# First-stage projections in rounded parts with weight loads in halves; the convolution's transitions and last norm by halves

## What was changed

In the first stage the weights and the mixed inputs of the four projections are split into f32r parts, and each float32 matmul becomes three f32r matmuls of the same shape. ScalarE rounds the weights of a projection (128 x 1024) and VectorE subtracts to get the remainder, both a step ahead of use; the mixed inputs are made by VectorE in units of 128 x 512, rounded by ScalarE and subtracted by GpSimd, with one buffer, in the last two steps of a pass. Weights are loaded in halves at eight points of the step, tokens in four pieces. In the convolution stage the output projection starts block by block, its first weights and those of the next half are prepared earlier, the last norm is done for each half of the tokens, most of it beside the output projection, and one reciprocal moves behind the first weights.

```diff
-        lerps = sb("lerps", [P, 2, 4, ND, PASS])
-        lerp = [{n: lerps[:, b, i, :, :] for i, n in enumerate("rkvg")} for b in range(2)]
-        wt = sb("wt", [P, 4, ND, P])
+        lerpR, lerpL = ({n: sb(f"lerp{x}_{n}", [P, ND, PASS], F32R) for n in "krgv"} for x in "RL")
+        wR, wL = ({n: sb(f"w{x}_{n}", [P, ND, P], F32R) for n in "krgv"} for x in "RL")
+        tmp = [sb(f"tmp{i}", [P, 2, PASS]) for i in range(3)]
+        wt = {n: sb(f"wt_{n}", [P, ND, P]) for n in "krgv"}
...
-        xx = [sb(f"xx{i}", [P, PASS]) for i in range(2)]
+        xx = xtok[:, :, :].rearrange("p a b -> p (a b)").rearrange("p (c n) -> p c n", n=PASS)
...
+        LERPS = "krgv"
+        MU = {"r": 0, "k": 2, "v": 3, "g": 5}
+        W_IN = {"r": 0, "k": 1, "v": 2, "g": 3}
+        UNITS = len(LERPS) * ND // 2
+
+        def unit(ps, name, i):
+
+            return ps * UNITS + LERPS.index(name) * (ND // 2) + i
+
+        def free(name, ps):
+
+            return {"k": ("pk", ps * NF), "r": ("prk", ps * NF + 1), "g": ("pg", ps * NF + 1), "v": ("pv", ps * NF + 1)}[name]
...
-                def load_x(ps):
+                def load_x(ps, i):
                     if ps:
-                        sp.wait_ge(s["xT"], ps * ND // 2)
-                    sp.dma_start(xtok[:, :, :], x_tok[ps]).then_inc(s["xtok"], 16)
-
-                load_x(0)
+                        sp.wait_ge(s["tmp"], ps * UNITS)
+                    b, t = i // 2, slice(i % 2 * HALF, (i % 2 + 1) * HALF)
+                    sp.dma_start(xtok[:, b, t], x_tok[ps][:, b, t]).then_inc(s["xtok"], 16)
+
+                for i in range(4):
+                    load_x(0, i)
...
+                    def half(name, i):
+                        ks = slice(i * (ND // 2), (i + 1) * (ND // 2))
+                        sp.dma_start(wt[name][:, ks, :], w_in[W_IN[name]][:, ks, cols]).then_inc(s["w" + name], 16)
+
+
+                    if m:
+                        sp.wait_ge(s["wL"], (m - 1) * len(LERPS) + 1)
+                    half("k", 0)
                     if m >= 3:
-                        store(m - 3)
-                    if m % NF == 3 and m // NF + 1 < NPS:
-                        load_x(m // NF + 1)
-                    sp.wait_ge(s["pg"], m + 1)
-                    sp.dma_start(wt[:, 3, :, :], w_in[3][:, :, cols]).then_inc(s["wg"], 16)
-                    sp.wait_ge(s["pv"], m + 1)
-                    sp.dma_start(wt[:, 2, :, :], w_in[2][:, :, cols]).then_inc(s["wv"], 16)
-
-                for n in range(STEPS - 3, STEPS):
+                        sp.wait_ge(s["pG"], m - 2)
+                    half("k", 1)
+                    if m:
+                        sp.wait_ge(s["wL"], (m - 1) * len(LERPS) + 2)
+                    if m >= 3:
+                        sp.wait_ge(s["py"], m - 1)
+                    half("r", 0)
...
-                def project(o, j, src, lo, hi):
+                def project(o, m, name, lo, hi):
+
+                    if lo == 0:
+                        pe.wait_ge(s["wL"], m * len(LERPS) + LERPS.index(name) + 1)
+                    if m % NF == 0:
+                        pe.wait_ge(s["lo"], unit(m // NF, name, (hi + 1) // 2 - 1) + 1)
                     for c in range(lo, hi):
-                        r = mm(o, wt[:, j, c, :], src[:, c, :], start=(c == 0), stop=(c == ND - 1))
+                        mm(o, wR[name][:, c, :], lerpR[name][:, c, :], start=(c == 0), stop=False)
+                        mm(o, wR[name][:, c, :], lerpL[name][:, c, :], start=False, stop=False)
+                        r = mm(o, wL[name][:, c, :], lerpR[name][:, c, :], start=False, stop=(c == ND - 1))
                     return r
...
+                def round_weights(m, names=LERPS):
+                    for name in names:
+                        act.wait_ge(s["w" + name], 32 * (m + 1))
+                        sem, count = free(name, 0)
+                        act.wait_ge(s[sem], count + m)
+                        a(wR[name][:, :, :], wt[name][:, :, :], ACT.Copy).then_inc(s["wR"], 1)
+
+                def round_lerp(ps, name, i):
+                    n = unit(ps, name, i)
+                    act.wait_ge(s["tmp"], n + 1)
+                    sem, count = free(name, ps)
+                    act.wait_ge(s[sem], count)
+                    a(lerpR[name][:, 2 * i:2 * i + 2, :], tmp[n % 3][:, :, :], ACT.Copy).then_inc(s["hi"], 1)
...
+                    lerps(15, ("r", 2), ("r", 3), ("g", 0))
...
                         decays(m, e)
+                    lerps(15, ("g", 1), ("g", 2), ("g", 3))
                     act.wait_ge(s["pE8"], ready)
                     copy(iv["E2"], 2, "E8")
                     if m is not None:
                         keys(m, e)
+                        if m + 1 < STEPS:
+                            round_weights(m + 1, "k")
...
                         bonus(m, e)
+                        if m + 1 < STEPS:
+                            round_weights(m + 1, "r")
                         gate(m, e)
+                    lerps(14, ("k", 0), ("k", 1), ("k", 2))
+                    lerps(15, ("v", 0), ("v", 1), ("v", 2), ("v", 3))
                     act.wait_ge(s["pP12"], ready)
                     copy_two(pr12, 4, "P12", scale=-1.0)
-                    prep, at = prepared(n)
+                    lerps(14, ("k", 3), ("r", 0), ("r", 1))
...
+                        if m + 1 < STEPS:
+                            round_weights(m + 1, "g")
                         vals(m, e)
+                        if m + 1 < STEPS:
+                            round_weights(m + 1, "v")
...
+                def low(l, x, rounded):
+
+                    return nc.gpsimd.tensor_tensor(l, x, rounded.bitcast(F32), ALU.subtract)
...
+                def low_lerp(ps, name, i):
+                    n = unit(ps, name, i)
+                    pool.wait_ge(s["hi"], n + 1)
+                    pair_of = slice(2 * i, 2 * i + 2)
+                    low(lerpL[name][:, pair_of, :], tmp[n % 3][:, :, :], lerpR[name][:, pair_of, :]).then_inc(s["lo"], 1)
+
                 def shift(ps, c):
-                    n = ps * ND + c
-                    pool.wait_ge(s["hTe"], n + 1)
-                    if n >= 2:
-                        pool.wait_ge(s["lerps"], n - 1)
-                    nc.gpsimd.tensor_tensor(xx[c % 2][:, :], hT[:, c, 0:PASS], hT[:, c, 1:PASS + 1], ALU.subtract).then_inc(s["xx"], 1)
+                    pool.wait_ge(s["hTe"], ps * ND + c + 1)
+                    pool.wait_ge(s["xT"], (ps + 1) * (ND // 2))
+                    nc.gpsimd.tensor_tensor(xx[:, c, :], hT[:, c, 0:PASS], hT[:, c, 1:PASS + 1], ALU.subtract).then_inc(s["xx"], 1)
...
+                    if prep and at == 14:
+                        for name, i in (("k", 0), ("k", 1), ("k", 2), ("k", 3), ("r", 0), ("r", 1)):
+                            low_lerp(prep, name, i)
+                    if prep and at == 15:
+                        for name, i in (("r", 2), ("r", 3), ("g", 0), ("g", 1), ("g", 2), ("g", 3)):
+                            low_lerp(prep, name, i)
+                        for i in range(ND // 2):
+                            low_lerp(prep, "v", i)
                     if m is not None:
                         bonus(m, pair[1 - par])
+                        if prep and at == 13:
+                            for c in range(ND):
+                                shift(prep, c)
...
-                def lerped(ps, c):
-                    v.wait_ge(s["xx"], ps * ND + c + 1)
-                    if ps >= 2:
-                        v.wait_ge(s["pv"], (ps - 1) * NF + 1)
-                    for name, j in (("r", 0), ("k", 2), ("v", 3), ("g", 5)):
-                        o = stt(lerp[ps % 2][name][:, c, :], xx[c % 2][:, :], dcols[:, 1 + j, c:c + 1], hT[:, c, 1:PASS + 1], ALU.mult, ALU.add)
-                    o.then_inc(s["lerps"], 1)
+                def lerped(ps, *units):
+                    for name, i in units:
+                        n = unit(ps, name, i)
+                        v.wait_ge(s["xx"], ps * ND + 2 * i + 2)
+                        if n >= 3:
+                            v.wait_ge(s["lo"], n - 2)
+                        for c in (2 * i, 2 * i + 1):
+                            mu = dcols[:, 1 + MU[name], c:c + 1]
+                            o = stt(tmp[n % 3][:, c % 2, :], xx[:, c, :], mu, hT[:, c, 1:PASS + 1], ALU.mult, ALU.add)
+                        o.then_inc(s["tmp"], 1)
+
+                def low_weights(m, names):
+                    for name in names:
+                        v.wait_ge(s["wR"], m * len(LERPS) + LERPS.index(name) + 1)
+                        tt(wL[name][:, :, :], wt[name][:, :, :], wR[name][:, :, :].bitcast(F32), ALU.subtract).then_inc(s["wL"], 1)
...
                     if m is not None:
                         columns(m, e2, m % NF)
+                        low_weights(m, "gv")
+                    if prep and at == 15:
+                        lerped(prep, ("g", 1), ("g", 2), ("g", 3))
```

(197 more changed lines are left out.)

38 lines of the change are left out of this document (14 added, 24 removed).

## What the kernel has to compute

```python
def rwkv7_time_mix(h, v_first, mu, w_in, ...):
    xx = token_shift(h) - h
    lerp = lambda j: h + xx * mu[j]
    xr, xw, xk, xv, xa, xg = (lerp(j) for j in range(N_LERP))
    r = xr @ w_in[0]
    k = xk @ w_in[1]
    v = xv @ w_in[2]
    g = xg @ w_in[3]
    ...
    y = wkv7_scan(rh, heads(decay), kh, vh, kk, kk * ah)
    ...

def short_conv_mix(h, w_in, conv_w, w_out):
    z = h @ w_in
    c, b, u, g = jnp.split(z, 4, axis=-1)
    cu = c * u
    conv = lax.conv_general_dilated(cu, ...)
    y = b * conv * jax.nn.silu(g)
    return y @ w_out

def first_block(x, ...):
    for i in range(DEPTH):
        ...
        x = x + out
    return rms_norm(x, final_norm)
```

## The kernel as it stood

| | us |
|---|---|
| median of 3 runs | 4359.32 (4358.48 to 4363.23) |
| profiled execution, its own time | 4357.32 |
| span of the profiled execution | 4355.6 |
| busy TensorE matmuls | 4059.7 (93%) |
| busy TensorE weight loads | 3155.0 (72%) |
| busy VectorE | 2287.4 (53%) |
| busy ScalarE | 1280.5 (29%) |
| busy GpSimd | 199.3 (5%) |
| granted TensorE clock, mean | 0.962 of full |

### One profiled run, no edit

How to read it: one execution, slowest core, us unless ns; L and a number is a source line. 1 busy time by engine, 2 the same in 40 slices (tenths; PEclk the granted TensorE clock), 3 DMA queues, 4 the chain that set the end, 5 groups by cost and what they waited for, 6 DMA issues and landing times. The chain is left out here.

```text
span 4355.6 us, 131695 instructions
## 1 busy us (share of the span) xinstructions
PE 4059.7 (93%) x58346; PEld 3155.0 (72%) x58346; DVE 2287.4 (53%) x5361; ACT 1280.5 (29%) x3027; POOL 199.3 (5%) x260
## 2 busy tenths in 40 slices
PE   6999999999999999999899799999997899686899
PEld 5888888888888888888667688788875566334664
DVE  4555645555555655555421544444433554988722
ACT  2223323332323322322221333222221233403441
POOL 1000000000000000000000000000000000000000
PEclk9999999999999999999899899999998999696999
DMA  2222222222222222222141333233322110000010
GB/s 77 88 76 67 80 79 71 77 73 71 76 83 71 67 73 77 70 78 76 50 132 39 102 96 96 82 101 96 96 82 49 27 29 20 37 5 1 1 54 34
DMA packets 520412, 289.54 MB, mean 66 GB/s; under 512 B 30256, under 2 KB 509728, under 8 KB 519904
## 3 DMA queue, kind: packets, MB, share of 16 engines
q1 hardware_dynamic: 519904, 281.88, 22.3%
HBM read 267.55 MB, written 12.58 MB: 64 GB/s over the span
## 5 line engine op out<-in xcount | busy, mean ns | idle before, releaser
L344 PE MATMUL a_bank<-a_lerps,a_wt 128*128 128x256 f32 x4096 | 1037.0, 394 | 2.6 <-DVE a_lerps L815 2.6
L344 PEld LDWEIGHTS a_bank<-a_lerps,a_wt 128*128 128x128 f32 x4096 | 731.3, 189 | 126.9 <-issue 21.2
L1208 PE MATMUL b_bank<-b_hR,b_wR 128*128 128x512 f32 x1024 | 399.8, 390 | 15.5 <-DVE b_wL L1213 15.5
L1208 PE MATMUL b_bank<-b_hL,b_wR 128*128 128x512 f32 x1024 | 399.6, 390 | 0.0
L1208 PE MATMUL b_bank<-b_hR,b_wL 128*128 128x512 f32 x1024 | 399.4, 390 | 0.0
L931 DVE TENSOR_TENSOR a_iv_X<-a_bank,a_iv_X 128x256 f32<-128x256 f32 x256 | 108.7, 425 | 412.3 <-PE a_bank L448 412.3
L1213 DVE TENSOR_TENSOR b_wL<-b_w,b_wR 128x1024 fp32r<-128x1024 f32 (+1 forms) x144 | 192.5, 1341 | 116.5 <-ACT b_wR L1296 103.6
L692 ACT ACTIVATE a_iv<-a_bank 128x512 f32<-128x512 f32 x192 | 114.6, 597 | 419.1 <-PE a_bank L454 266.2
L1208 PEld LDWEIGHTS b_bank<-b_hR,b_wR 128*128 128x128 f32 x1024 | 192.9, 188 | 56.2 <-issue 16.1
L1208 PEld LDWEIGHTS b_bank<-b_hR,b_wL 128*128 128x128 f32 x1024 | 193.0, 188 | 40.3
L1208 PEld LDWEIGHTS b_bank<-b_hL,b_wR 128*128 128x128 f32 x1024 | 193.0, 188 | 39.9
(11 more groups left out here) (449 smaller groups left out, 7884.2 us busy)
## 6 DMA issues: line engine op xcount, KB each, us to landing
a_wt<-in_a_w_in SPq DMA_DIRECT2D x256, 512.0 KB, 4.1
b_w<-in_b_w_in SPq DMA_DIRECT2D x128, 512.0 KB, 4.0
b_w<-in_b_w_out SPq DMA_DIRECT2D x16, 1024.0 KB, 5.5
rwkv_out<-a_ybuf SPq DMA_DIRECT2D x64, 128.0 KB, 5.6
m_w<-in_a_w_out SPq DMA_DIRECT2D x16, 512.0 KB, 3.8
s_wp<-in_w_in SPq DMA_DIRECT2D x12, 512.0 KB, 3.7
a_xtok<-in_x SPq DMA_DIRECT2D x4, 1024.0 KB, 7.0
m_two<-rwkv_out SPq DMA_DIRECT2D x16, 256.0 KB, 3.0
```

The lines of the kernel that those rows point to most:

```text
L344: r = mm(o, wt[:, j, c, :], src[:, c, :], start=(c == 0), stop=(c == ND - 1))
L1208: m = nc.tensor.matmul(o, a, b, start=(first and i == 0), stop=(last and i == 2))
```

## Expected

TensorE, 99% busy, was taken to set the first stage's time. 4359 - 250 (matmuls) + 30 (stalls) + 35 (start, pass changes) - 35 (convolution, last norm) = 4139 us; predicted 4140 us, between 4070 and 4230.

## Timing with the edit

The edit saved 2.2% of the run time.

The changed kernel takes 4263.36 us (median of 4 runs, 4260.73 to 4269.33), against 4360.23 us of the kernel before beside it: 97 us less, a ratio of 0.978 (95% interval 0.9767 to 0.9792). The profiled execution has a span of 4267.6 us, where the one of before had 4355.6.

A forecast was written before the change was run, and what follows sets the result against it.

The forecast's parts named there:

- The saving of a projection matmul: First stage: three f32r matmuls replace each float32 one, saving 0.12 to 0.155 us for each of 2,048, taken as 250 us.
- The start and the pass changes: First step and three pass changes: inputs pass through VectorE, ScalarE and GpSimd with one buffer, costing some 35 us.
- Stalls of the chain: First stage: added VectorE subtractions and ScalarE roundings mostly fall into waits for TensorE; 30 us come back as stalls.
- The convolution's 35 us: Convolution stage: about 20 us off waits for subtracted weights and about 15 more from the last norm.
- TensorE's waits for subtracted weights: Convolution: TensorE waits 30.7 us for subtracted weights, of which about 20 go.
- the last norm: Ahead of the next block's 28.1 us wait: the norm is half hidden, saving about 15 us.
- The way to the slower side: First stage: shorter fills no longer cover the chain, VectorE's 343 us of subtractions all land on it; 4452 us, slower 5%.

## Review

### Why the prediction was wrong

The forecast was 4140 us (4070 to 4230), the measured time 4263.36 us. The direction was right; the size was not, and one term of the sum did most of it. In the profiled executions, 88 us apart, the faster projection matmuls saved 151 us and the convolution 35, while the start and the three changes of pass took back 70 and stalls 25; 3 more came elsewhere.

Some words first. A step is one of the 64 of the first stage. 63 intervals from one step to the next were timed: 57 ordinary ones, and steps 14 and 15, the last two before each of the three changes of pass. A fill is a run of two to four projection matmuls between two groups of the chain's small matmuls; a step has nine. The pitch is the time from one start to the next inside a run.

**The saving of a projection matmul was sized at 250 us and is 151.** This is the main cause. The forecast put a float32 matmul at 506 ns, the busy time of the projections over their number (1037.0 us over 2,048), and three f32r matmuls at about 0.35 us. The second number held: f32r matmuls of 128 x 256 start 0.119 us apart, three make 0.357 us. The first did not: inside a fill a float32 matmul takes 0.432 us (two records 0.216 us apart), and with each of the 2,048 issued twice the kernel before took 875 us longer, 0.427 us for each. The rest of the 506 ns belongs to the ends of the fills: the first and last matmul of a fill take about 0.2 us more, 113 us in all, and the modelled end of the last record runs 0.07 us into the group behind it, 40 us in all. The 0.2 us stay whatever the type: a fill of four took 1.93 us before and 1.62 after. So 0.075 us were saved for each matmul, 2.4 us a step, 151 us in the 63 intervals. The forecast set the busy time of one kind, ends included, against the pitch of the other.

**The start and the pass changes were sized at 35 us and cost 70.** The first solve begins 26.5 us later (92.7 us where it was 66.2), and in the three pass changes steps 14 and 15 came out 43.7 us above what the faster matmuls alone would have made of them: they changed by -1.2 and +30.5 us, where six steps at 2.4 us should have saved 14.4. With the inputs of the first pass kept for all four the kernel gained 40.5 us and step 15 fell from 42.6 to 30.2 us. The forecast named the new inputs as the cause (they go through VectorE, ScalarE and GpSimd in turn, with one buffer), which holds at the pass changes, but it had no row for the length of that chain. VectorE's work sits there too, though the weights' share of it is small: with their subtraction cut short, step 15 still took 39.5 us. No run takes the start apart. In its trace TensorE's waits ahead of the projections are 22.2 us, and the two longest kinds end with the subtracted weights:

```profile
PE a_bank L394 <- DVE a_wL_r L931: 10.1, 1, 10.1
PE a_bank L394 <- DVE a_wL_k L931: 4.3, 1, 4.3
PE a_bank L394 <- issue: 3.9, 1, 3.9
PE a_bank L394 <- DVE a_scr L960: 3.9, 1, 3.9
```

Before, these waits were 2.6 us:

```profile
PE a_bank L344 <- DVE a_lerps L815: 2.6, 3, 1.2
```

The granted clock is at its lower level (0.50) for 34 of the first 93 us, in stretches that begin in or right behind one of TensorE's waits; before, it was for 3.4 of 66 us.

**Stalls of the chain were put at 30 us, and about 25 came, for another reason.** That the size came near was luck. Ordinary steps exceed their shortest by 36.3 us in all, where they exceeded it by 11.6 before. The forecast blamed VectorE's subtractions; with these cut to almost nothing, ordinary steps stayed the same (30.52 against 30.54 us), and in no ordinary step does TensorE wait over 0.15 us for VectorE, ScalarE or GpSimd. The longer gaps are TensorE standing still mostly inside its own groups of small matmuls, 30 of them (17.2 us) where there were 6 (2.3 us), each ending 1.1 to 1.65 us after a load of instructions. They make 15 of the 25 us; the cause of the rest is not shown. That late instructions are the cause is inferred from this pattern and from one change: with the weight loads no longer spread over the step, these gaps grew to 49.5 us and the kernel took 42 to 44 us longer. How a weight load holds up an instruction load was not isolated. The Trainium skill, "Runtime: NRT & Kernel Launch", section "Instruction fetch mechanics", says that an engine's instructions are refilled in blocks of 16 KiB through a DMA queue of its own and that the cost of crossing a block is mostly hidden. The trace agrees on the size (16,384 bytes). That the cost is mostly hidden fits the kernel before, with 6 gaps over 0.4 us at some 390 loads, and the changed one less well, with 30 at some 400; with the weight loads in a bunch there were 56.

**The convolution's 35 us held.** The changed mix and convolution stages alone took 36.6 us off the kernel before; in the traces the convolution's stretch is 34.9 us shorter. The forecast gave 20 us of it to TensorE's waits for subtracted weights and 15 to the last norm. Up to the end of the output projection 13.2 us came off, and behind it 21.6 (43.9 to 22.3); some 9 us of the norm's own matmuls moved from the second part into the first, so an estimate for the two terms is 22 and 13. The waits for subtracted weights lost 17.8 us (30.7 to 12.9), and with them went 17 us at the lower granted clock (0.50), in two stretches that began in these waits. The wait ahead of the next block lost 8.7 us (28.1 to 19.4).

**The way to the slower side, that the subtractions would all land on the chain, did not happen.** VectorE's wait for TensorE ahead of the solve's additions halved, from 412.3 to 211.5 us, and TensorE kept setting the ordinary steps: with one f32r product in three left out the shortest steps fell by the 3.8 us that 32 pitches make. The kernel gained 167 us by it and not 244. Of the 77 us that are missing the gaps inside ordinary steps, which grew to 62.9 us, make 46, and steps 14 and 15, which the matmuls set less or not at all, make 18. The subtraction was also cheaper than forecast, 1.21 us and not 1.34: that mean was of a group with a second, larger shape.

Against the forecast of -220 us the profiled executions differ by -88: 99 us too much saving in the matmuls, 35 too little for start and pass changes, 5 too much for stalls, and 3 in stretches that neither part of the sum names (99 + 35 - 5 + 3 = 132).

### What to carry to other kernels

Price an instruction that is to be replaced by its pitch in the middle of a run of the same kind, on both sides of the comparison; busy time over count holds the ends of each run, which the replacement pays again. Where inputs get two more engines in a row and lose their second buffer, price that chain where it is needed first (the start, the pass change), not by its share of busy time. When a kernel of many small instructions gets faster, look for "issue" waits inside groups, and try to spread other loads: here weight loads in a bunch cost 42 to 44 us.

### What the runs showed of the hardware

An f32r matmul of 128 x 256 follows the last after 0.119 us, with a weight load for each, where one of 128 x 512 did after 0.22 to 0.23 us: three of them instead of one in float32 save 17% (0.357 against 0.432 us), not the 30% that busy time suggested. At the start of the changed kernel, between 46 and 51 us, the granted clock is 0.50 of full, which is the lower of its two levels (1.2 GHz), and the same matmuls start 0.21 us apart. Going from small matmuls (32 x 32, 64 x 64) to a run of these and back costs TensorE about 0.2 us beyond the pitches, the same in float32 and in f32r. TensorE stood still for up to 1.1 us at a time inside groups of matmuls where the profile shows no wait for another engine, each time until 1.1 to 1.65 us after a load of instructions had landed.
